# Gate and up products of an expert's last column group, side by side in one PSUM pair

### What is the reference?

```python
def swiglu(h, wg, wu, wd):
    return (jax.nn.silu(h @ wg) * (h @ wu)) @ wd

def moe_ffn(h, w_router, wg, wu, wd):          # h 256 x 1024; wg, wu 1024 x 3584; wd 3584 x 1024
    ...
    logits = (hf @ w_router).astype(jnp.float32)
    topv, topi = lax.top_k(logits, TOP_K)
    wts = jax.nn.softmax(topv, axis=-1)
    gate = jnp.sum(jax.nn.one_hot(topi, N_EXPERTS, dtype=jnp.float32) * wts[..., None], axis=1)
    out = jnp.zeros_like(hf)
    for e in range(N_EXPERTS):
        out = out + gate[:, e:e + 1].astype(hf.dtype) * swiglu(hf, wg[e], wu[e], wd[e])
    return out.reshape(b, s, d)
```

### What does the change do?

The last group's four gate/up units become units named "both". Each holds two row blocks of 128 with 512 gate and 512 up columns, filled by two transfers that count on the same semaphore (hence 32 instead of 16). The first two quarters of a product are gate columns and the last two up columns; so all gate/up products are 256 columns wide. Gate lies in PSUM partitions 0 to 63 and up in 64 to 127 of the same banks; SiLU reads the one and writes to the partitions of the other. Act and actT of the last group hold 256 columns per row group, so its transposes double in number. SiLU waits for the end of the group's units. The order of the calls on ScalarE, VectorE and TensorE is that of before.

```diff
--- before.py
+++ after.py
@@ -35,6 +35,7 @@
 CAP = 32 * SG
 LOW = 32 * (SG - 1)
 BIG = 3.0e38
+HP = P // 2
 QP = P // 4
 FIRST = 7
 X_HALVES = 6
@@ -238,7 +239,7 @@
     ST = moe("sel_slot", [P, SEQ], F32R, late)
     yh = place("y_hi", [P, D], F32R, place_of["mem_hi"])
     yl = place("y_lo", [P, D], F32R, place_of["mem_hi"] + 4096)
-    aT = [place("actT", [P, 2 * SG, P], F32, place_of["mem_lo"]), place("actT_end", [P, SG, P], F32, place_of["mem_lo"] + 4096)]
+    aT = [place("actT", [P, 2 * SG, P], F32, place_of["mem_lo"]), place("actT_end", [P, 2 * SG, P], F32, place_of["mem_lo"] + 4096)]
     gfin = place("g_final_rows", [P, D], F32, moe_top)
 
     SPLITS = [place_of[f"{w}{(U0 - SPL + i) % SPL}"] for i in range(SPL) for w in ("whi", "wlo")]
@@ -301,14 +302,22 @@
                 order.append((w, g, part))
 
         for g in range(len(GROUPS)):
-            add_group("gate", g, GATE)
-            add_group("up", g, UP)
+            if GROUPS[g][1] == 2:
+                add_group("gate", g, GATE)
+                add_group("up", g, UP)
+            else:
+                GATE[g] = UP[g] = len(order)
+                for part in range(4):
+                    order.append(("both", g, part))
             if g:
                 add_group("down", g - 1, DOWN)
         add_group("down", len(GROUPS) - 1, DOWN)
         assert len(order) == BODY
 
 
+        GATE_END = [GATE[g] + 4 for g in range(len(GROUPS))]
+        UP_END = [UP[g] + 4 for g in range(len(GROUPS))]
+        LOADS = [32 if w == "both" else 16 for w, _, _ in order]
         T_AFTER = [GATE[g + 1] + 3 for g in range(len(GROUPS) - 2)] + [GATE[-1] + 1, DOWN[-1] - 2]
         SCATTER_AFTER = (GATE[0] + 3, GATE[0] + 3, UP[0] + 1, UP[0] + 2)
         ST_AFTER = GATE[1] + 1
@@ -322,8 +331,10 @@
 
             return SG - 1 if isinstance(v, int) and v in LIGHT else SG
 
-        def quarter(g):
-            return GROUPS[g][1] * C // 4
+        def landed(i, v):
+
+            m = i % MR
+            return every(v, LOADS[m] + LOADS[m + MR], LOADS[i] + (LOADS[m] if i >= MR else 0))
 
         def y_piece(g, q):
 
@@ -385,11 +396,19 @@
                     t = moe_raw(i)
                     w, g, part = order[i]
                     j, n = GROUPS[g]
+                    if w == "both":
+                        k = 2 * part
+                        dst = t.rearrange("p (k h n) -> p k h n", k=2, h=2)
+                        for h, name in enumerate(("w_e_gate", "w_e_up")):
+                            src = a[name][0][bass.ds(e, 1), k * P:(k + 2) * P, j * C:(j + 1) * C]
+                            sp.dma_start(dst[:, :, h, :], src.rearrange("e (k p) n -> p (e k) n", p=P)
+                                         ).then_inc(moe_loaded[i % MR], 16)
+                        return
                     if w == "down":
                         k, kk = 4 * j + 2 * part, 2
                         src = a["w_e_down"][0][bass.ds(e, 1), k * P:(k + kk) * P, :]
                     else:
-                        kk = 4 // n
+                        kk = 2
                         k = kk * part
                         src = a["w_e_" + w][0][bass.ds(e, 1), k * P:(k + kk) * P, j * C:(j + n) * C]
                     dst = t.rearrange("p (k n) -> p k n", k=kk)
@@ -842,18 +861,19 @@
 
                 def silu(g, v, n_groups):
 
-                    w = n_groups * quarter(g)
-                    act.wait_ge(s["unit_used"], every(v, BODY, U0 + GATE[g] + 2 * GROUPS[g][1]))
+                    w = n_groups * 256
+                    act.wait_ge(s["unit_used"], every(v, BODY, U0 + GATE_END[g]))
                     if g:
                         act.wait_ge(s["act_ready"], every(v, NG4, g))
                     else:
                         act.wait_ge(s["y_ready"], every(v, 2, 2))
-                    act.activation(silu_t[:, 0:w], ps[:, 0:2, :].rearrange("p a b -> p (a b)")[:, 0:w], ACT.Silu
+                    to, of = (slice(HP, P), slice(0, HP)) if g == NG4 - 1 else (slice(0, P), slice(0, P))
+                    act.activation(silu_t[to, 0:w], ps[of, 0:2, :].rearrange("p a b -> p (a b)")[:, 0:w], ACT.Silu
                                    ).then_inc(s["silu_ready"], 1)
 
                 def act_t_copy(g, v, n_groups):
 
-                    w = n_groups * quarter(g)
+                    w = n_groups * 256
                     act.wait_ge(s["t_done"], every(v, NG4, g + 1))
                     if 0 < g < NG4 - 1:
                         act.wait_ge(s["unit_used"], every(v, BODY, U0 + DOWN[g - 1] + 2 * GROUPS[g - 1][1]))
@@ -1231,11 +1251,13 @@
 
                 def act_rows(g, v, n_groups):
 
-                    w = n_groups * quarter(g)
-                    dve.wait_ge(s["unit_used"], every(v, BODY, U0 + UP[g] + 2 * GROUPS[g][1]))
+                    w = n_groups * 256
+                    dve.wait_ge(s["unit_used"], every(v, BODY, U0 + UP_END[g]))
                     dve.wait_ge(s["silu_ready"], every(v, NG4, g + 1))
                     dve.wait_ge(s["t_done"], every(v, NG4, g))
-                    dve.tensor_tensor(act_t[:, 0:w], silu_t[:, 0:w], ps[:, 2:4, :].rearrange("p a b -> p (a b)")[:, 0:w],
+                    of, b0 = (slice(HP, P), 0) if g == NG4 - 1 else (slice(0, P), 2)
+                    dve.tensor_tensor(act_t[of, 0:w], silu_t[of, 0:w],
+                                      ps[of, b0:b0 + 2, :].rearrange("p a b -> p (a b)")[:, 0:w],
                                       ALU.mult).then_inc(s["act_ready"], 1)
 
                 def visit(v, n_groups=SG, after_groups=SG, more=True):
@@ -1596,17 +1618,16 @@
                             ins.then_inc(s["g_done"], 1)
 
                 def unit_landed(i, v):
-                    pe.wait_ge(moe_loaded[i % MR], every(v, 16 * BODY // MR, 16 * (i // MR + 1)))
+                    pe.wait_ge(moe_loaded[i % MR], landed(i, v))
 
                 def gate_up(i, v, n_groups):
 
                     w_name, g, part = order[i]
-                    n = quarter(g)
-                    kk = 4 // GROUPS[g][1]
-                    b0 = 0 if w_name == "gate" else 2
+                    n, kk = 256, 2
+                    b0 = 2 if w_name == "up" else 0
                     o = ps[:, b0:b0 + 2, :].rearrange("p a b -> p (a b)")
                     if part == 0 and g:
-                        pe.wait_ge(s["silu_ready" if w_name == "gate" else "act_ready"], every(v, NG4, g))
+                        pe.wait_ge(s["act_ready" if w_name == "up" else "silu_ready"], every(v, NG4, g))
                     unit_landed(i, v)
                     w = moe_raw(i).rearrange("p (k n) -> p k n", k=kk)
                     for k in range(kk):
@@ -1629,7 +1650,7 @@
                     else:
                         pe.wait_ge(s["actT_ready"], every(v, NG4, g))
                     o = ps[:, 6:8, :].rearrange("p a b -> p (a b)")
-                    for f in range(n_groups * GROUPS[g][1]):
+                    for f in range(2 * n_groups):
                         ins = pe.transpose(o[:, f * P:(f + 1) * P], act_t[:, f * P:(f + 1) * P], ident[:])
                     ins.then_inc(s["t_done"], 1)
 
@@ -1644,7 +1665,8 @@
                     for k in range(2):
                         f = 2 * part + k
                         for h in range(n_groups):
-                            lhs = aT[g // (NG4 - 1)][:, h * n + f % n, f // n * QP:(f // n + 1) * QP]
+                            q0 = f // 2 * QP + (HP if g == NG4 - 1 else 0)
+                            lhs = aT[g // (NG4 - 1)][:, 2 * h + f % 2, q0:q0 + QP]
                             for q in range(4):
                                 ins = pe.matmul(o[q * QP:(q + 1) * QP, h * 256:(h + 1) * 256], lhs,
                                                 w[:, k, q * 256:(q + 1) * 256],
```

### What does the profiler show before the change?

One profiled execution on the slowest core, in us unless ns is written; L12 is line 12 of the kernel. 1 busy time (PEld: TensorE's weight loads), 2 busy tenths in 40 slices (PEclk: granted clock), 3 DMA queues, 4 the chain that ended last, 5 costly groups with the idle time before them and its releaser, 6 DMA issues. The chain is left out here.

```text
span 1617.8 us, 44901 instructions
## 1 busy us (share of the span) xinstructions
PE 1573.3 (97%) x21006; PEld 1230.6 (76%) x21006; DVE 496.2 (31%) x563; ACT 407.9 (25%) x502; POOL 33.5 (2%) x119
## 2 busy tenths in 40 slices
PE   8999999999999999999999999999999998999996
PEld 7999898998989998985675656766666566656654
DVE  4555655554456556451002020020020100110102
ACT  5444454543344434530001010010010100100102
POOL 1000000000000001012000000000000000000000
PEclk9999999999999999999999999999999999999998
DMA  9555644456465555399989999999999999999892
GB/s 339 181 176 176 211 156 136 152 196 195 164 212 179 195 168 178 145 407 383 385 323 399 406 407 402 408 408 395 369 356 403 408 404 405 407 392 393 339 403 96
DMA packets 164191, 479.57 MB, mean 296 GB/s; under 512 B 8516, under 2 KB 13732, under 8 KB 164004
## 3 DMA queue, kind: packets, MB, share of 16 engines
q1 hardware_dynamic: 164004, 476.69, 78.8%
HBM read 475.61 MB, written 1.05 MB: 295 GB/s over the span
## 5 line engine op out<-in xcount | busy, mean ns | idle before, releaser
L1618 PE MATMUL ps<-slot,h_slots 128*32 128x256 f32 (+1 forms) x10752 | 531.8, 354 | 21.9 <-issue 21.8
L1618 PEld LDWEIGHTS ps<-slot,h_slots 128*32 128x32 f32 x10752 | 333.4, 110 | 204.5 <-issue 38.3
L908 DVE TENSOR_TENSOR wlo<-raw,whi 128x2048 fp32r<-128x2048 f32 (+1 forms) x116 | 259.1, 2236 | 211.1 <-ACT whi L576 210.9
L1314 PE MATMUL ps<-a_hi,whi 128*128 128x256 f32 x992 | 281.4, 284 | 0.0
L1314 PE MATMUL ps<-a_hi,wlo 128*128 128x256 f32 x992 | 280.7, 283 | 0.0
L1314 PE MATMUL ps<-a_lo,whi 128*128 128x256 f32 x992 | 280.7, 283 | 0.0
L576 ACT ACTIVATE whi<-raw 128x2048 fp32r<-128x2048 f32 (+1 forms) x116 | 217.0, 1870 | 165.1 <-PE ps L1314 108.3
L1649 PE MATMUL ps<-slot,actT 128*32 128x256 f32 x4032 | 227.2, 382 | 0.2 <-issue 0.2
L1649 PEld LDWEIGHTS ps<-slot,actT 128*32 128x32 f32 x4032 | 143.2, 111 | 76.0 <-issue 3.0
L1314 PEld LDWEIGHTS ps<-a_lo,whi 128*128 128x128 f32 x992 | 190.4, 192 | 0.1
L1314 PEld LDWEIGHTS ps<-a_hi,whi 128*128 128x128 f32 x992 | 190.4, 192 | 0.1
(11 more groups left out here) (245 smaller groups left out, 1356.9 us busy)
## 6 DMA issues: line engine op xcount, KB each, us to landing
slot<-in_w_e_gate SPq DMA_DIRECT2D x112, 1024.0 KB, 14.5
slot<-in_w_e_up SPq DMA_DIRECT2D x112, 1024.0 KB, 14.4
slot<-in_w_e_down SPq DMA_DIRECT2D x112, 1024.0 KB, 13.8
raw<-in_w_in SPq DMA_DIRECT2D x32, 1024.0 KB, 5.3
raw<-in_w_xk SPq DMA_DIRECT2D x8, 1024.0 KB, 5.1
raw<-in_w_xv SPq DMA_DIRECT2D x8, 1024.0 KB, 5.0
raw<-in_w_mix_out SPq DMA_DIRECT2D x8, 1024.0 KB, 5.0
raw<-in_w_xq SPq DMA_DIRECT2D x8, 1024.0 KB, 5.1
```

Source lines behind the costliest of these rows:

```text
L908: dve.tensor_tensor(wlo[n % SPL][:, 0:size], raw[n % RAW][:, 0:size], whi[n % SPL][:, 0:size].bitcast(F32), ALU.subtract).then_inc(s["lo_r ...
L1314: ins = pe.matmul(o[:, d, :], w[wi][:, k, d * P:(d + 1) * P], xs[xi][:, k0 + k, :], start=first and d % 2 == 0, stop=last, skip_group_chec ...
L1618: ins = pe.matmul(o[q * QP:(q + 1) * QP, h * n:(h + 1) * n], he[:, kt, h * QP:(h + 1) * QP], w[:, k, q * n:(q + 1) * n], start=kt == 0 and ...
```

### How long did it take before?

| | before |
|---|---|
| median of 3 runs | 1619.09 us (1617.74 to 1621.47) |
| the profiled execution | 1619.56 us |
| its span | 1617.8 us |
| expert stage in it (from the first to the last gate/up and down product) | about 724 to 1603 us |
| TensorE matmuls busy | 1573.3 us, 97% |
| ScalarE / VectorE busy | 407.9 / 496.2 us |
| DMA | 479.57 MB, mean 296 GB/s; about 400 GB/s in the expert stage |
| mean granted TensorE clock | 0.991 of full speed |

### What was predicted before the run?

The prediction took TensorE to set the expert stage's time, its matmuls busy 856.2 of 880 us. It summed 1619 - 29 (old stops) + 2.5 (transposes) + 15.6 (new stop) = 1608 us, range 1602 to 1615.

### Faster or slower?

New time over old: 0.9891, so faster.

The kernel after the change takes 1601.45 us (median of 4 runs, 1600.77 to 1602.04), the kernel before took 1618.62 us in the same comparison: ratio 0.9891, 95% interval 0.9878 to 0.9905. That is 17.2 us less.

What follows compares the result with a forecast made beforehand.

Steps and rivals of the forecast that it cites:

- the new stop: Down products of the third group wait for the last SiLU, then the actT copy: 2.1 or 1.7 us a visit, 15.6 us.
- the doubled transposes: Last group's transposes double: 3 more cost about 0.4 us, in all some 2.5 us added.
- no streaming time is saved: Last group's gate/up products: narrow ones are no slower per column, so halving their count saves no streaming time.
- the stops are waits for instructions: Third visit's narrow products stop 1.20 and 2.52 us, 128 matmuls apart, read as waiting for blocks of instructions.
- the price of the old stops: Last groups: 23.8 us of idle time, about 29 us with drain around each stop, nearly all expected to go.
- a falling clock: In the new stop ahead of the down products, the clock might fall and add 5 us more.
- the feared 1627 us: Late instruction blocks around the new stop keep half the old idle, clock falls; slower by over 0.2% had chance 0.06.

### Why the prediction missed the time though its mechanisms held

The forecast said 1608 us, range 1602 to 1615; measured were 1601.45 us, against 1618.62 before.

**Main cause of the outcome: TensorE no longer waits for its own instructions in the last group.** That took away 33.5 us; a new wait for ScalarE (14.6 us) and twice the transposes (1.5 us net) gave part of it back, which leaves about 17 us of gain. Narrow products of 128 columns take about half the time of wide ones (192 in 5.42 and in 10.57 us), so they use up instructions twice as fast, and while the weight transfers hold the DMA engines (share 1.03) the next block of instructions came late: 14 stops, 12 of them of 1.2 to 2.5 us, and 128 matmuls and 128 weight loads between the two of one last group. With the products cut to 128 columns again and all else of the new kernel kept, the stops came back and the time rose to 1631.75 us. With the kernel before and an eighth of the weight bytes they vanished, and it took 1585.64 us, 33.0 us less. The new loading units by themselves bring nothing: narrow products in them, with the new stop taken away, gave 1621.32 us, 2.7 us above before, of which the doubled transposes explain 2.3.

**Nearly right: no streaming time is saved.** The forecast read that from 192 products of 128 columns in 5.42 us and 192 of 256 in 10.57 us. Its own rows show a small difference, 2 x 5.42 = 10.84 us for as many columns, which it put at nothing. In the new kernel, 96 wide ones take 5.36 us instead of 5.42. What this saves, about 0.1 us in a visit of three row groups, is told below.

**Right: the stops are waits for instructions.** The forecast inferred it from the 128 matmuls between two stops. The traces show it: in the third visit of before the instruction packets start 6.2 us apart, and each of the two stops ends 1.4 to 1.5 us after one of them is over; the same delay, 1.2 to 1.5 us, stands behind each of the 43 stops of this kind in the three kernels with narrow products and full weight transfers. The pages of the profile agree on the size: 165 packets hold 2.70 MB, 16.4 KB each, and 2,578 instructions fewer are 10 packets and 0.16 MB fewer, about 62 bytes an instruction; a packet is then about the 256 instructions (128 matmuls, 128 weight loads) between two stops. The traces show 165 and 155 packets of instructions during the span, so here instructions are traffic of the run.

**The step that failed: the price of the old stops, put at about 29 us.** It was the 23.8 us of idle time plus some 5 us of drain and restart around the stops. From its first gate/up product to the first down product of its own activations, the last groups of the eight visits take 218.0 us together in the kernel before, and 184.5 us in the same kernel without stops (with an eighth of the weight bytes): the stops cost 33.5 us. The missing term is the clock. In three of the eight visits the granted clock was 0.50 for 3.4 us from about the end of the second stop on, which makes a mean of 0.92, 0.91 and 0.91 over 20 us, together 5.2 us of full-speed time (in the fourth visit 1.00 up to the end of the second stop, 0.86 in the 12 us behind it); 23.8 + 5.2 leaves 4.5 us for drain and restart, close to the forecast's 5. The single executions point the same way: of 13 of the kernel before, the two fastest, 1615.31 us each, had mean granted clocks of 0.995 and 0.994, and the five at 0.991 took 1618.36 to 1620.72 us. Against the 1585.64 us without stops, the two fastest put the price of the stops at 29.7 us, nearly the forecast's 29. The forecast named a falling clock only as a danger of the new stop, and did not read the windows of before, where it stood, as part of what the old stops cost.

**Right in kind, a little too dear: the new stop.** The forecast saw that on ScalarE the last SiLU, which now waits for all units of the group, still stood ahead of the copy that the down products need, and priced it at 15.6 us. It shows as idle time of mostly 1.76 us in a visit of three row groups and 1.33 in one of two, 12.9 in all; with the copy put first the last groups shrink from 200.6 to 186.0 us, so it cost 14.6 us, and the kernel takes 1587.68 us. Part of this is luck. The forecast took 0.66 us for the SiLU and 0.73 for the copy, which are means over several shapes; in a visit of three row groups they take 0.80 and 0.81 us. Of its 2.1 us it thus left 0.71 for hand-overs and drain, where 1.96 - 1.61 = 0.35 were measured, and the two errors nearly cancel. The clock did not fall in the new stop (1.00 around it), and no old idle time stayed; the feared 1627 us needed both.

**Right for itself, but one small gain was missing beside it: the doubled transposes, put at 2.5 us.** In an undisturbed visit of three row groups the step from the last group's transposes to the next product is 0.81 us with six of them and 0.48 with three, 0.33 us more, and 0.22 us more in one of two: about 2.3 us in all. The wide products give some of it back: from the start of the first half of them to the transposes it is 5.30 us instead of 5.36 with narrow ones, and for the second half 5.21 instead of 5.26. So without stops of either kind the last groups take 186.0 us with wide products and doubled transposes and 184.5 with neither: 1.5 us net, so the wide products saved about 0.8 us.

The sum with the measured terms is 1618.6 - 33.5 + 14.6 + 1.5 = 1601.2 us, against 1601.45. All three misses, 4.5, 1.0 and 1.0 us, lay on the same side, and together they make nearly all of the 6.6 us between forecast and measurement.

### What carries over to other kernels?

Stops of an engine without a releaser, at even distances counted in instructions, may be instructions that come late, as they were here; look for them where short instructions run while the DMA engines are full (here products of 128 columns, 192 in 5.42 us, at a DMA share of 1.03). The times of the packets in the instruction queue can confirm it. What helped here was more work for each instruction (wider products), while loading the weights in other units brought nothing. Price a stop by the whole stretch against the same stretch undisturbed, since restart and granted clock cost more on top: here 33.5 us for 23.8 us of idle time. And when a unit of work is merged so that one engine's step waits longer, look at what stands behind that step in the engine's own order: here swapping two calls was worth another 13.8 us.

### What did the runs show of the hardware beyond the forecast?

- While the weights flow at a DMA share of 1.03, instruction packets (16.4 KB, 1.1 us each) start about 6.2 us apart under the narrow products of the third visit. At a share of 0.15 the same products get them 3.7 to 4.2 us apart and never stop.
- An added stop can hide other ones: with the 1.7 us stop for the copy in place, the narrow products' idle time was 21.1 us instead of 25.0, and going narrow cost 30.3 instead of 33.6 us.
- With one stop of 1.76 us in a last group the granted clock stayed at 1.00, while around two stops (1.20 and 2.52 us) in the third visit of before its mean over 20 us was 0.92. It fell in three of the five visits of three row groups before the change, and why the others were spared stays open.
- Without stops the stretches repeat to 0.01 us (26.49 us in all five visits of three row groups, copy first); with them, before, they spread from 30.46 to 32.70 us.
